# Latent attention heads write their outputs transposed, with row sums from products with ones, and the differential half is turned during the latent maps

## The diff under test

The latent heads' value products swap their operands: the values become stationary and `prT` moving, so that a pair of heads writes its outputs transposed into one bank, 64 partitions for each head, and products with a tile of ones give the row sums in the same layout. VectorE takes a reciprocal of 128x256 sums and multiplies into `aT` directly. The exponentials of the latent maps no longer accumulate. `sub_norm` and `sub_scale` come one pair earlier, ScalarE's squares too, and only the differential half is turned, tile 0 before the last latent products and tile 1 behind them. Rows of `w_out` are loaded in another order, to match.

```diff
@@ gains and weights
-        for hd in range(DH):
-            gain[64 + 16 * hd:80 + 16 * hd, l, 1] = diff_subln[l].reshape(DV // KD, KD)
+        gain[:, l, 1, KD // 2:] = diff_subln[l][:, None]
+DT_BANK = (1, 5)
+OUT_K = (4, 5, 6, 7, 0, 1, 2, 3)
-                    src = w[layer].rearrange("(p k) n -> p k n", k=KD)[:, :, c * CB:(c + 1) * CB]
+                    w = w_out[layer].rearrange("(k p) n -> p k n", p=P) if kind[:3] == "out" else \
+                        w_ple_gate[layer].rearrange("(p k) n -> p k n", k=KD)
+                    src = w[:, :, c * CB:(c + 1) * CB]
@@ ScalarE
+                    if m >= MAPS:
+                        act.activation(prb[:, m % 2, 0:P], PS[:, b, 0:P], ACT.Exp, bias=nbias[:, m, 0:1],
+                                       scale=qsc[:, kind, 0, 0, hd:hd + 1])
+                        act.activation(prb[:, m % 2, P:3 * P], PS[:, b, P:3 * P], ACT.Exp, bias=nbias[:, m, 1:2],
+                                       scale=qsc[:, kind, 0, 1, hd:hd + 1]).then_inc(s_exp.sem, 1)
+                        return
...
-                    if m >= 2:
+                    if m > MAPS:
+                        act.wait_ge(*s_OT.at(l, (m - MAPS) // 2))
+                    elif m >= 2:
                         act.wait_ge(*s_O.at(l, m))
...
-                    if m == MAPS + 2:
+                    if m == MAPS:
 
                         act.wait_ge(*s_od.at(l))
                         act.activation(junk.rearrange("p (t n) -> p t n", t=TT), ocat[:, :, 512:1024],
                                        ACT.Square).then_inc(s_junk.sem, 1)
                 for t in range(TT):
-                    evac(l, 1, t)
+                    act.wait_ge(*s_dT.at(l, t + 1))
+                    act.activation(aT[:, 4:8, t * P:(t + 1) * P], bank(DT_BANK[t]).rearrange("p (k t) -> p k t", k=4),
+                                   ACT.Copy, scale=g_in[:, l, 1, 4:5]).then_inc(s_dTc.sem, 1)
@@ VectorE
+                def output_pair(m):
+
+                    c = (m - MAPS) // 2
+                    dve.wait_ge(*s_OT.at(l, c + 1))
+                    scale = rtmp[:, 0:SEQ]
+                    link(nc.vector.reciprocal(scale, PS[:, O_BANK[0], SEQ:2 * SEQ]))
+                    tt(aT[:, c, :], PS[:, O_BANK[0], 0:SEQ], scale, ALU.mult).then_inc(s_OTe.sem, 1)
...
-                    else:
-                        hd = m - MAPS
-                        src = bank(b).rearrange("p (t n) -> p t n", t=TT)[:, :, 0:MV]
-                        tt(ocat[:, :, MV * hd:MV * (hd + 1)], src, rinv[:, m, :].unsqueeze(2).broadcast_to([P, TT, MV]),
-                           ALU.mult).then_inc(s_Oe.sem, 1)
...
+                    if m == MAPS + 2:
+                        sub_norm()
                     if m == MAPS + 4:
-                        sub_norm()
-                    if m == MAPS + 6:
                         sub_scale()
-                    output(m)
-                    output(m + 1)
-                dve.wait_ge(*s_Oe.at(l))
-                dve.sem_inc(s_oc.sem, 1)
-                for t in range(TT):
-                    evac(l, 1, t)
+                    if m < MAPS:
+                        output(m)
+                        output(m + 1)
+                    else:
+                        output_pair(m)
@@ TensorE
+                def latent_values(m):
+
+                    pe.wait_ge(*s_Tv.at(l, m // 2 + 1))
+                    pe.wait_ge(*s_Ts.at(l, m // 2 + 1))
+                    if m == MAPS:
+                        pe.wait_ge(*s_Oe.at(l))
+                    else:
+                        pe.wait_ge(*s_OTe.at(l, (m - MAPS) // 2))
+                    for what in range(2):
+                        for t in range(TT):
+                            for j in range(2):
+                                hd = m + j - MAPS
+                                v = vm[:, t, hd * MV:(hd + 1) * MV] if what == 0 else ones[:, 0:MV]
+                                c = what * SEQ + t * P
+                                ins = mm(PS[j * MV:(j + 1) * MV, O_BANK[0], c:(what + 1) * SEQ], v,
+                                         prT[:, j, 2 * t * P:(2 + t) * P], start=(t == 0), stop=(t == TT - 1))
+                    ins.then_inc(s_OT.sem, 1)
+
+                def turn_diff(t):
+
+                    pe.wait_ge(*s_oc.at(l))
+                    for k in range(4):
+                        ins = tr(PS[:, DT_BANK[t], k * P:(k + 1) * P], ocat[:, t, 512 + k * P:512 + (k + 1) * P])
+                    ins.then_inc(s_dT.sem, 1)
...
-                    values(m)
-                    values(m + 1)
-
-                turn_tile(l, 1, ocat, 0)
-                turn_tile(l, 1, ocat, 1)
+                    if m < MAPS:
+                        values(m)
+                        values(m + 1)
+                    else:
+                        if m == 14:
+                            turn_diff(0)
+                        latent_values(m)
+                turn_diff(1)
...
-                    for k in range(KD):
-                        ins = mm(bank(4 + 2 * t + c), aT[:, k, t * P:(t + 1) * P], w[:, k, :], start=(k == 0),
-                                 stop=(k == KD - 1))
+                    for k in OUT_K:
+                        if t == 0 and c == 0 and k == 3:
+                            pe.wait_ge(*s_OTe.at(l))
+                        ins = mm(bank(4 + 2 * t + c), aT[:, k, t * P:(t + 1) * P], w[:, k, :], start=(k == OUT_K[0]),
+                                 stop=(k == OUT_K[-1]))
...
-                aT_ready(l, 1, 0)
+                pe.wait_ge(*s_dTc.at(l, 1))
+                pe.wait_ge(*s_OTe.at(l, 3))
                 out_part(0, 0)
+                pe.wait_ge(*s_dTc.at(l, 2))
                 out_part(0, 1)
-                aT_ready(l, 1, 1)
```

More of the change, by code:

```diff
@@ L208 @@
 GU_BANK, H_BANK, Y_BANK, LAST_BANK = 4, 5, 6, 7
+NTH = {0: 0, 2: 1, 3: 2}
+OUT_K = (4, 5, 6, 7, 0, 1, 2, 3)
 class Stage:
@@ L411, in trunk_kernel @@
         s_hn1 = stage("hn1", 1)
-        s_tr = stage("tr", 4 * 4)
-        s_aTv = stage("aTv", 4 * 2)
-        s_aTs = stage("aTs", 4 * 2)
+        s_tr = stage("tr", 3 * 4)
+        s_aTv = stage("aTv", 3 * 2)
+        s_aTs = stage("aTs", 3 * 2)
         s_z = stage("z", 4)
@@ L448, in trunk_kernel @@
         s_Ts = stage("Ts", 8)
-        s_O = stage("O", 16)
-        s_Oe = stage("Oe", 16)
+        s_O = stage("O", MAPS)
+        s_Oe = stage("Oe", MAPS)
+        s_OT = stage("O_transposed", MH // 2)
+        s_OTe = stage("O_transposed_scaled", MH // 2)
+        s_dT = stage("diff_turned", TT)
+        s_dTc = stage("diff_turned_copied", TT)
         s_od = stage("od", 1)
@@ L566, in load @@
                     c = int(kind[-1])
-                    w = w_out if kind[:3] == "out" else w_ple_gate
-                    src = w[layer].rearrange("(p k) n -> p k n", k=KD)[:, :, c * CB:(c + 1) * CB]
+                    w = w_out[layer].rearrange("(k p) n -> p k n", p=P) if kind[:3] == "out" else \
+                        w_ple_gate[layer].rearrange("(p k) n -> p k n", k=KD)
+                    src = w[:, :, c * CB:(c + 1) * CB]
                     dst = slots(item, KD, CB)
@@ L767, in evac @@
             def evac(l, n_, t):
-                act.wait_ge(*s_tr.at(l, 4 * n_ + 2 * t + 2))
+                act.wait_ge(*s_tr.at(l, 4 * NTH[n_] + 2 * t + 2))
                 for k in range(4, 8):
@@ L1032, in gains @@
                 dve.wait_ge(loaded["small"], 48)
-                nc.vector.memset(g_in[0:64, :, 1, :], 1.0)
                 for l in range(DEPTH):
                     init = 0.8 - 0.6 * math.exp(-0.3 * l)
-                    ts(g_in[64:P, l, 1, :], g_in[64:P, l, 1, :], 1.0 - init, None, ALU.mult)
+                    ts(g_in[:, l, 1, KD // 2:], g_in[:, l, 1, KD // 2:], 1.0 - init, None, ALU.mult)
                     tt(g_k[0:NOPE, l:l + 1], g_nope[0:NOPE, l, 0:1], g_nope[0:NOPE, l, 1:2], ALU.mult)
@@ L1059, in evac @@
             def evac(l, n_, t):
-                dve.wait_ge(*s_tr.at(l, 4 * n_ + 2 * t + 1))
+                dve.wait_ge(*s_tr.at(l, 4 * NTH[n_] + 2 * t + 1))
                 g = g_in[:, l, n_, 0:4].unsqueeze(2).broadcast_to([P, 4, P])
@@ L1192, in output @@
                     b = O_BANK[m % 2]
[L1193 to L1198, removed]
-                        else:
[L1200 to L1206, removed]
-                            else:
-                                link(ins)
-                    else:
-                        hd = m - MAPS
-                        src = bank(b).rearrange("p (t n) -> p t n", t=TT)[:, :, 0:MV]
-                        tt(ocat[:, :, MV * hd:MV * (hd + 1)], src, rinv[:, m, :].unsqueeze(2).broadcast_to([P, TT, MV]),
-                           ALU.mult).then_inc(s_Oe.sem, 1)
+                    src = bank(b).rearrange("p (t n) -> p t n", t=TT)[:, :, 0:DV]
+                    dst = ocat[:, :, 512 + DV * (m // 2):512 + DV * (m // 2 + 1)]
+                    w = rinv[:, m, :].unsqueeze(2).broadcast_to([P, TT, DV])
```

(28 more changed lines are left out.)

## The computation

```python
def layer(h, i):
    z = rms_norm(h, attn_norm[i]) @ w_in[i]
    c_q, c_kv, k_rope, dq, dk, dv = split(z)
    # latent group: 8 heads, keys of 96, values of 64
    o_mla = softmax_attention(q, k, v)              # 256 x (8 * 64)
    # differential group: 4 heads, two softmax maps each, values of 128
    o = attention(map0) - lam * attention(map1)
    o_diff = rms_norm(o, diff_subln[i]) * (1.0 - lambda_init)   # norm per head
    h = h + concatenate([o_mla, o_diff]) @ w_out[i]
    h = h + hierarchical_moe(rms_norm(h, ffn_norm[i]))
    return h + sigmoid(rms_norm(h, ple_norm[i]) @ w_ple_gate[i]) * (p[i] @ w_ple_proj[i])
```

## Where the time went without the edit

| what | value |
|---|---|
| median of 3 runs | 877.45 us |
| profiled execution | 875.5 us |
| its span | 873.7 us |
| mean granted TensorE clock | 0.988 |
| TensorE busy | 815.7 us (93%) |
| VectorE busy | 316.8 us (36%) |
| ScalarE busy | 263.5 us (30%) |
| GpSimd busy | 58.7 us (7%) |
| DMA | 243.81 MB, mean 279 GB/s |

### Profiler output for the unedited kernel

One profiled execution on the slowest core, in us unless ns is written; L12 is line 12 of the kernel. 1 busy time (PEld: TensorE's weight loads), 2 busy tenths in 40 slices (PEclk: granted clock), 3 DMA queues, 4 the chain that ended last, 5 costly groups with the idle time before them and its releaser, 6 DMA issues.

```text
span 873.7 us, 13507 instructions
## 1 busy us (share of the span) xinstructions
PE 815.7 (93%) x4686; PEld 457.1 (52%) x4686; DVE 316.8 (36%) x855; ACT 263.5 (30%) x616; POOL 58.7 (7%) x65
## 2 busy tenths in 40 slices
PE   4999989799999999998999989997999999999987
PEld 2445764565555555544444468555555555554443
DVE  1554851742222222223222558228322222222232
ACT  2212642323232232223310247223232322322230
POOL 0333000000000000000042210010000000000000
PEclk9999999899999999999999989998999999999999
DMA  9651000999999999999154400039899999999941
GB/s 336 227 195 47 13 1 1 407 354 419 416 418 417 417 418 417 417 419 395 66 183 166 144 14 2 1 126 420 349 417 417 417 417 419 416 418 418 412 159 49
DMA packets 55922, 243.81 MB, mean 279 GB/s; under 512 B 4048, under 2 KB 6736, under 8 KB 39248
## 3 DMA queue, kind: packets, MB, share of 16 engines
q1 hardware_dynamic: 55040, 242.35, 69.4%
q10 hardware_dynamic: 848, 1.03, 0.3%
HBM read 242.31 MB, written 1.05 MB: 279 GB/s over the span
## 4 chain that ended last, share of the span: by engine, by line
PE 73%; DVE 8%; SPq 6%; DMA 6%; issue 3%; ACT 2%; POOL 1%; DVEq 0%; ACTq 0%; POOLq 0%
PE PS L1799 19%; PE PS L1545 12%; PE PS L1831 10%; PE PS L1872 6%; PE PS L1711 6%; PE PS L1843 6%; PE PS L1517 5%; DMA ring<-in_w_up 5%; SPq L575 4%; PE PS L1767 2%; SPq L579 2%; PE PS L1553 1%; PE PS L1560 1%; SPq L522 1%; PE PS L1644 1%
## 5 line engine op out<-in xcount | busy, mean ns | idle before, releaser
L1799 PE MATMUL PS<-ring,aT 128*64 128x256 f32 x1984 | 225.5, 380 | 6.1 <-DMA ring<-in_w_up 6.1
L1799 PEld LDWEIGHTS PS<-ring,aT 128*64 128x64 f32 x1984 | 142.1, 137 | 106.6 <-issue 44.9
L1831 PE MATMUL PS<-ring,ocat 128*64 128x512 f32 x512 | 123.5, 604 | 0.0
L1545 PE MATMUL PS<-ring,aT 128*128 128x512 f32 (+1 forms) x256 | 109.5, 584 | 6.4 <-ACT aT L771 4.0
L1433 DVE TENSOR_TENSOR ocat<-ocat,PS 128x128 f32<-128x128 f32 x64 | 18.4, 288 | 209.1 <-ACT ocat L936 205.6
L1545 PEld LDWEIGHTS PS<-ring,aT 128*128 128x128 f32 x256 | 48.6, 194 | 64.5 <-issue 63.0
L932 ACT ACTIVATE ocat<-PS 128x256 f32<-128x256 f32 x64 | 24.6, 384 | 179.3 <-PE PS L1799 179.3
L1843 PE MATMUL PS<-pdt,tok 64*128 64x512 f32 x496 | 74.1, 417 | 1.1 <-DVE tok L1458 1.1
L926 ACT ACTIVATE pdt<-PS,aT 128x512 fp32r<-128x512 f32 x62 | 42.6, 688 | 104.4 <-PE PS L1831 104.4
L1872 PE MATMUL PS<-ring,aT 128*128 128x512 f32 x128 | 55.9, 593 | 2.6 <-DVE aT L1063 2.6
L1843 PEld LDWEIGHTS PS<-pdt,tok 64*128 64x128 f32 x496 | 41.9, 184 | 31.2 <-issue 23.1
(11 more groups left out here) (258 smaller groups left out, 785.5 us busy)
## 6 DMA issues: line engine op xcount, KB each, us to landing
ring<-in_w_gate SPq DMA_DIRECT2D x64, 1024.0 KB, 15.6
ring<-in_w_up SPq DMA_DIRECT2D x64, 1024.0 KB, 17.7
ring<-in_w_down SPq DMA_DIRECT2D x64, 1024.0 KB, 18.1
ring<-in_w_in SPq DMA_DIRECT2D x6, 2048.0 KB, 13.8
ring<-in_w_out SPq DMA_DIRECT2D x4, 2048.0 KB, 9.3
ring<-in_w_ple_gate SPq DMA_DIRECT2D x4, 2048.0 KB, 20.6
ring<-in_w_in SPq DMA_DIRECT2D x2, 1664.0 KB, 14.1
w_proj<-in_w_ple_proj SPq DMA_DIRECT2D x2, 1024.0 KB, 11.5
```

Source lines behind the costliest of these rows:

```text
L1545: ins = mm(PS[:, b, 0:n], aT[:, k, t * P:(t + 1) * P], w[:, k, :], start=(k == 0), stop=(k == KD - 1))
L1799: ins = mm(PS[half * BLK:(half + 1) * BLK, GU_BANK, 0:FF], xb, w[half][:, k, :], start=(k == 0), stop=(k == KD - 1))
L1831: ins = mm(PS[half * BLK:(half + 1) * BLK, bank_, :], hT[:, r % 2, k, :], w[:, k, half * CB:(half + 1) * CB], start=(k == 0), stop=(k == K ...
```

## On the chip

The kernel now needs 0.71% more time.

The changed kernel takes 882.05 us (median of 10 runs, 877.48 to 884.29) against 876.23 us before (10 runs, the three behind the 877.45 among them): the ratio is 1.0071, with a 95% interval of 1.0050 to 1.0091, so it is slower by about 6 us, where no change or a small gain was forecast.

The account below looks back on a forecast made before the run. VectorE was taken to set the pace at the end of each layer's latent maps, with TensorE's output projection waiting. A gain of 1.3 us a layer, 2.6 us in two layers, stood behind the forecast of 875 us, 80% range 872 to 885.

Parts of the forecast that it names:

- the cost of the wide reciprocal: In each latent pair's output on VectorE: reciprocal over 256 elements taken as 0.42 us, like a multiplication.
- The gain of the rest: End of each layer's latent maps: scaling ends about 1.3 us earlier, work behind it unchanged; 2.6 us in two layers.
- The products: Latent value products on TensorE: 0.227 us each when two lie side by side, 1.3 to 1.4 us a pair of heads.
- The four terms of the new end: Behind the scaling: third pair's output 0.84, copy 0.55, last products 1.35, turns 0.6; given as 3.35 us, equal to the old.
- The rival: Wide reciprocal at eight times a multiplication's cost by the element, 2.2 us: 3.3 us a layer, 884 us; slower had 0.42.
- neither case of the prediction: Ahead of the output projection: cheap reciprocal, 1.3 us a layer gained, or slow reciprocal, 3.3 us a layer lost.
- the other case: Wide reciprocal on VectorE costs as a multiplication, 0.42 us, so each layer gains 1.3 us.

## Review

### Why the prediction was wrong

The main cause of the 6 us is VectorE's reciprocal over 128x256 sums: 1.756 us each, three of them in the chain ahead of the output projection in each layer. With a plain copy in its place and nothing else changed, the changed kernel took 872.63 us, 0.9962 of the kernel before; with it, 1.0071.

- **The step that failed is the cost of the wide reciprocal.** The prediction took 0.42 us for it, as for a multiplication of that width, because a reciprocal of two elements takes 0.157 us, no more than other small operations. Two elements show little but the fixed part. Measured: 0.157 us at 2, 0.954 at 128, 1.756 at 256, so 6.3 ns an element against about 1 ns for the multiplication. The term was short by 1.34 us, three times a layer. The Trainium skill, VectorE: DVE Perf Modes, in "First, the fixed hardware budget", says that reciprocal is an iterative divide with a repeat count of eight. A cost by the element several times that of a multiplication fits it; the factor here is six, not eight.
- **The gain of the rest, put at 1.3 us a layer, held.** With the copy, the stage, from VectorE's copy of the first latent map to where the chain of waits passes to the output projection, fell from 14.24 to 13.12 us in both layers, 1.12 us; to the end of the projection's first 32 records it is 1.36 us. The kernel fell by 2.9 us in the median.
- **Its account was only partly right.** The prediction had the gain from the differential norm being moved up one pair. Moved up alone, in the kernel before, it made the last outputs 1.3 us later and the kernel slower (1.0067, with a lower clock in four of six runs): value products that had run beneath the scaling then ran behind it. The changed kernel differs besides in that nothing of the latent half is turned, that the turns and ScalarE's copy of the differential half's first tile come before the last latent products, and that only the last product of the projection's first part waits for the last output. The gain comes with these differences; how much each gives was not measured by itself.
- **The products were sized nearly right.** A pair of latent heads was put at 1.3 to 1.4 us and takes 1.52 to 1.54 in the chain. One after another its 16 records in the trace (two for each product) would need about 2.6 us, an estimate from the output projection, where a record of 512 columns takes 0.43 us (13.73 us for 32); so products with 64 stationary columns do overlap here.
- **Two sums are slightly off.** The four terms of the new end add up to 3.34 us, not 3.35, and three reciprocals of 2.2 us instead of 0.42 are 5.3 us more, not 5.4. Neither changes the forecast.
- **The rival had the right mechanism, and its time came near in part by chance.** It took a reciprocal with several times the multiplication's cost by the element, 2.2 us and 884 us in all; the reciprocal was 1.756 us and the kernel 882.05. It had 0.8 us hidden in waits, and 0.44 us was hidden (4.01 us of extra reciprocals made 3.57 us of stage). At full clock the stage grew by 2.45 us, not 3.3; a fall of TensorE's clock, in neither case of the prediction, made up part of the distance. The prediction gave a slower kernel a chance of 0.42 and put its point on the other case, on the strength of the two-element row.
- **What was in neither case is TensorE's clock.** TensorE waits 3.04 us for VectorE before the third pair's products, where it waits 1.53 us with the copy. In layer 1 of the profiled execution the granted clock was 0.59 over the 3 us after this idle time, and that pair's products took 2.85 us instead of 1.54: the stage was 3.76 us longer than before in layer 1 and 2.45 in layer 0. Layer 0 had the same idle time and no such fall, so it varies. In the runs, a lower mean clock goes with a longer time: the changed kernel took 877.48 us at 0.992 and 884.29 us at 0.982, the kernel before 871.86 us at 0.992 and 874.6 to 876.9 at 0.988. At the same mean clock the changed kernel is 5.6 us slower (0.992, one run each) or 3.4 us slower (0.988, one run of 878.99 against a median of 875.55); two stages at full clock are 4.9 us. How much of the median's difference is a lower clock is not settled. By the Trainium skill, TensorE: Matmul & The Clock Gate, Part 1, the clock has two levels, 1.2 and 2.4 GHz. The trace agrees: with a wide reciprocal added to each latent pair of the kernel before, the granted clock stood at 0.50 and the same value product took 0.43 us instead of 0.22.

### What to carry to other kernels

Size an operation from a row of its own width: the fixed part of a small one says nothing of its cost by the element; here it was a reciprocal that cost six times a multiplication. Turning per-query sums of two values per partition into a full tile by products with ones saves turns, but it makes the reciprocal 256 elements wide where it was 2; at 128 elements, gain and cost cancelled here. An operation moved off the chain frees nothing if what it covered then runs behind it.

### What the runs showed of the hardware

- VectorE's float32 reciprocal from PSUM takes 0.954 us for 128x128 and 1.756 us for 128x256, 6.3 ns an element; a copy of 128x256 takes 0.420 us and a multiplication 0.425.
- TensorE's clock can fall in a stage where it waits on VectorE, though the program has it at work 93% of the time. With one more reciprocal of 1.76 us in each latent pair of the kernel before, TensorE was busy 1.60 and 1.93 of two stretches of 4 us, and the granted clock went from 1.00 in the first to 0.61 in the second and then 0.50, the lower level. All four runs had a mean clock of 0.973 and took 894.7 to 897.5 us, 21 us more, though the eight reciprocals are 14 us: the added wait on another engine cost half as much again here.
